# Squares of the attention outputs summed by TensorE instead of by element-wise adds, and fewer keep-warm products while the experts are chosen

## The diff under test

In the score stage the element-wise adds of squares on GpSimd (pairs 1, 2, 5, 6) and on VectorE (pairs 3 and 7) are gone. Instead `sums_pe` runs after each of the eight pairs and accumulates in one PSUM place, which is held from the first pair of a half to its last. The four tiles of squares are used in another order, with the waits that go with it.

In the choice of the experts the keep-warm products are fewer: five in place of sixteen before the count products, six in place of fifteen before the token products. The sixteen behind the list products stay; they are issued at the end of `place` instead of at the start of the next function, which is the same place in TensorE's program.

```diff
--- before.py
+++ after.py
@@ -2070,7 +2070,7 @@
 
 def square_of(p):
 
-    return (p + 3) % 4
+    return 3 if p < 2 else (p - 2) % 4
 
 
 def second_walk(S, table_load=nothing, table=nothing, qk=nothing, qk_hi=nothing, qk_lo=nothing, forget_product=nothing, forget=None, scores=nothing,
@@ -2289,9 +2289,12 @@
                     m.then_inc(*q.up("weighed", p))
 
     def weigh_sums(p):
+        if p % 4 == 0:
+            held["norm", p // 4] = K.bk.hold("mean", "y2", p // 4)
+        s, before = held["norm", p // 4]
+        sums_pe(S, s, before, C.tmp[square_of(p)], ("ssq", "y2", p), T2, [("y2sq", p)], p % 4 == 0, p % 4 == 3)
         if p % 4 == 3:
-            s, before = K.bk.take("mean", "y2", p // 4)
-            sums_pe(S, s, before, C.tmp[square_of(p)], ("ssq", "y2", p), T2, [("y2sums", p)])
+            K.bk.release("mean", "y2", p // 4)
 
     def out(half, t, c):
         out2_pe(S, half, t, c)
@@ -2387,7 +2390,7 @@
         for w in q(("weighed", p), *after("start3")):
             e.wait_ge(*w)
         e.activation(C.y[p // 4][0][:, p % 4, :], s[:, :], ACT.Copy, scale=K.small2[:, 8 + p:9 + p]).then_inc(*q.up("y2h", p))
-        for w in q(*((after("start3"), [("fC", 3)], [("fC", 3)], [("fC", 3), ("forget_rest",)], [("y2sums", 1)])[p] if p < 5 else [("y2sums", p - 3) if p < 7 else ("ssq", "y2", 3)])):
+        for w in q(*((after("start3"), [("ssq", "y2", 0)], [("fC", 3)], [("fC", 3)], [("fC", 3), ("forget_rest",)])[p] if p < 5 else [("ssq", "y2", p - 4)])):
             e.wait_ge(*w)
         e.activation(C.tmp[square_of(p)][:, :], s[:, :], ACT.Square).then_inc(*q.up("y2sq", p))
     second_walk(S, qk_hi=qk_hi, forget=forget(), scores=scores, turn_p=turn_p, weigh=weigh)
@@ -2482,11 +2485,6 @@
             e.wait_ge(*w)
         hi, lo = (y[:, p % 4, :] for y in C.y[p // 4])
         e.scalar_tensor_tensor(lo, K.bank["y2l", p][:, :], K.small2[:, 8 + p:9 + p], hi.bitcast(F32), ALU.mult, ALU.subtract).then_inc(*q.up("y2l", p))
-        if p % 4 == 3:
-            a, b = (C.tmp[square_of(j)][:, :] for j in (p, p - 1))
-            for w in q(("y2sq", p), ("y2sums", p - 1)):
-                e.wait_ge(*w)
-            e.tensor_tensor(a, a, b, ALU.add).then_inc(*q.up("y2sums", p))
 
     def weigh_sums(p):
         if p % 4 == 3:
@@ -2525,11 +2523,6 @@
         e.tensor_scalar(P[:, 0:n], P[:, 0:n], stat[:, c0 + 3:c0 + 4], 0.0, ALU.mult, ALU.add).then_inc(*q.up("normal2", u))
 
     def weigh_sums(p):
-        if p % 4 in (1, 2):
-            a, b = (C.tmp[square_of(j)][:, :] for j in (p, p - 1))
-            for w in q(("y2sq", p), ("y2sq", p - 1) if p % 4 == 1 else ("y2sums", p - 1)):
-                e.wait_ge(*w)
-            e.tensor_tensor(a, a, b, ALU.add).then_inc(*q.up("y2sums", p))
         if p % 4 == 3:
             f = p // 4
             root_pool(S, stat[:, 16 + 8 * f:20 + 8 * f], stat[:, 32 + 8 * f:36 + 8 * f], T2, [("mean", "y2", f)], ("root", "y2", f))
@@ -2723,9 +2716,7 @@
             for w in q(event, *free):
                 e.wait_ge(*w)
             return e.matmul(warm[:, 0:128], K.ones[:, :], K.ones[:, :], start=True, stop=True)
-        for _ in range(4):
-            keep_warm("logitsmm", 3)
-        for step in ("max", "e4_max", "key4", "k1", "other4", "v1", "key1", "k2", "M1", "v2", "key2", "k3"):
+        for step in ("key4", "other4", "key1", "M1", "key2"):
             keep_warm("choose", 3, step)
         s, before = K.bk.hold("at_past")
         at, cnt = s[:, 0:NE * T2], s[:, NE * T2:NE * T2 + NE]
@@ -2737,10 +2728,8 @@
             e.wait_ge(*w)
         e.matmul(cnt, K.ones[:, :], R.A[:, T2 - 1, :], start=False, stop=True, skip_group_check=True)
         e.matmul(at, R.const("tri", 128), flat(R.A), start=False, stop=True, skip_group_check=True).then_inc(*q.up("at"))
-        for step in ("cmp", "nb", "inc", "past", "H2", "G3", "p16b", "MM", "slot", "whole", "hi"):
+        for step in ("cmp", "inc", "H2", "MM", "whole", "here"):
             keep_warm("place", step)
-        for _ in range(4):
-            keep_warm("place", "here")
         n = 2 * T2
         s3, before3 = K.bk.take("tokens")
         for j in range(n):
@@ -2756,8 +2745,11 @@
             m = e.matmul(s3[:, 0:2 * G_ALL], R.ones_at[:, j, :], R.what2[:, j, :, :].rearrange("p w g -> p (w g)"), start=j == 0, stop=j == n - 1)
             if j == n - 1:
                 m.then_inc(*q.up("listmm"))
-        K.warm = lambda: keep_warm("listmm")
+        for i in range(WARM):
+            m = keep_warm("listmm")
+        m.then_inc(*q.up("warm"))
         K.bk.places.append((s, (("place", "H1"), ("place", "many"))))
+        K.bk.release("warm")
     last_walk(S, out=lambda t, c: out2_pe(S, 1, t, c), turn=turn, logits=logits, place=place)
 
 
@@ -3470,10 +3462,6 @@
                 for w in q(("yin", t)):
                     e.wait_ge(*w)
                 e.matmul(held["tail.to_x", t, c][0][:, :], K.ident[:, :], E.yin[t][:, j, 512 * c:512 * c + 512], start=False, stop=False)
-    for i in range(WARM):
-        m = K.warm()
-    m.then_inc(*q.up("warm"))
-    K.bk.release("warm")
     experts_walk(S, "pe", turn_x=turn_x, up=up, turn_up=turn_up, down=down, add=add, add_rows=add_rows)
 
 
```

## The program it belongs to

```python
for layer in range(DEPTH_2):
    h = _rmsnorm(x, attn_norm[layer])
    proj = h @ w_in[layer]
    ...
    o_dil = _rmsnorm(o_dil.reshape(B, T, D_DIL), out_norm_dil[layer])
    o_fox = _rmsnorm(o_fox.reshape(B, T, D_FOX), out_norm_fox[layer])
    x = x + jnp.concatenate([o_dil, o_fox], axis=-1) @ w_out[layer]
    h2 = _rmsnorm(x, ffn_norm[layer]).reshape(B * T, D)
    y = _hierarchical_moe(h2, ...)
    x = x + y.reshape(B, T, D)
...
# in _hierarchical_moe
group_probs = jax.nn.softmax(group_logits, axis=-1)
g1, g_idx = lax.top_k(group_probs, 1)
sel = jnp.take_along_axis(expert_logits, g_idx[:, :, None], axis=1)[:, 0]
top_v, top_i = lax.top_k(sel, TOP_K_IN_GROUP)
```

## The kernel as it stood

| what | before |
|---|---|
| time, median of 3 runs | 1337.34 us (1337.33 to 1342.32) |
| the profiled execution's own time | 1337.34 us |
| its span in the trace | 1335.5 us |
| TensorE busy | 1277.2 us, 96% of the span |
| VectorE, ScalarE, GpSimd busy | 662.2, 524.9, 538.9 us |
| score stage, about | 840 to 1010 us |
| choice and lists, about | 1043 to 1068 us |
| granted TensorE clock, 1044.5 to 1048 us | 0.50 |
| granted TensorE clock, 1052.5 to 1060 us | 1.00 |
| granted TensorE clock, 1062 to 1065 us | 0.50 |
| VectorE add of two squares (L2489) | 0.68 us, twice |
| start of the first product behind the sums at 1010.65 | 1011.46 us |
| longest wait of a score product for y2l (L2264) | 1.39 us |

### Profiler output for the unedited kernel

One profiled execution on the slowest core, in us unless ns is written; L12 is line 12 of the kernel. 1 busy time (PEld: TensorE's weight loads), 2 busy tenths in 40 slices (PEclk: granted clock), 3 DMA queues, 4 the chain that ended last, 5 costly groups with the idle time before them and its releaser, 6 DMA issues. The chain is left out here.

```text
span 1335.5 us, 20477 instructions
## 1 busy us (share of the span) xinstructions
PE 1277.2 (96%) x7788; PEld 925.0 (69%) x7788; DVE 662.2 (50%) x1358; ACT 524.9 (39%) x1121; POOL 538.9 (40%) x552
## 2 busy tenths in 40 slices
PE   7999999999999999999999999999989989989995
PEld 6766777878888878667888987767668933333332
DVE  5555995147741587973774331544454511111125
ACT  4312343357652344434665333655452221111111
POOL 0213698344445446874334521665261101111121
PEclk9999999999999999999999999999999799999998
DMA  9782111140013231022001222221046779999985
GB/s 395 302 295 95 48 47 48 48 158 2 1 48 111 80 117 63 32 79 80 2 1 47 82 95 87 81 102 48 32 158 254 297 291 419 422 419 416 418 346 210
DMA packets 42513, 209.58 MB, mean 157 GB/s; under 512 B 7255, under 2 KB 9687, under 8 KB 33184
## 3 DMA queue, kind: packets, MB, share of 16 engines
q1 hardware_dynamic: 34192, 194.59, 37.5%
q0 software_dynamic: 5760, 10.27, 2.1%
q10 hardware_dynamic: 2448, 3.21, 0.8%
HBM read 201.46 MB, written 17.30 MB: 164 GB/s over the span
## 5 line engine op out<-in xcount | busy, mean ns | idle before, releaser
L438 POOL TENSOR_TENSOR wlo<-raw,whi 128x512 fp32r<-128x512 f32 x102 | 141.3, 1389 | 140.8 <-ACT whi L426 135.8
L3421 PE MATMUL ps<-gu,XT 128*64 128x512 f32 x608 | 135.7, 595 | 8.6 <-DVE XT L3533 5.1
L426 ACT ACTIVATE whi<-raw 128x512 fp32r<-128x512 f32 x124 | 76.8, 629 | 149.1 <-PE ps L881 112.3
L1165 DVE SCALAR_TENSOR_TENSOR z<-glu,small,z 128x798 f32<-128x798 f32 (+1 forms) x120 | 132.5, 1153 | 0.8
L881 PE MATMUL ps<-hxh,whi 128*128 128x512 f32 x304 | 129.3, 425 | 0.5 <-ACT whi L426 0.5
L881 PE MATMUL ps<-hxh,wlo 128*128 128x512 f32 x304 | 120.1, 395 | 2.1 <-POOL wlo L438 2.1
L881 PE MATMUL ps<-hxl,whi 128*128 128x512 f32 x304 | 120.6, 397 | 0.0
L3421 PEld LDWEIGHTS ps<-gu,XT 128*64 128x64 f32 x608 | 45.0, 137 | 86.7 <-issue 75.9
L1708 POOL TENSOR_SCALAR P<-P,stat 128x768 f32<-128x768 f32 (+1 forms) x80 | 65.5, 821 | 72.2 <-DVE stat L1670 71.1
L1617 ACT ACTIVATE P<-ps,stat 128x768 f32<-128x768 f32 (+1 forms) x80 | 65.1, 814 | 59.0 <-DVE stat L1663 58.3
L1663 DVE TENSOR_REDUCE stat<-ps 128x1 f32<-128x768 f32 (+1 forms) x72 | 66.6, 925 | 22.5 <-PE ps L1568 22.2
(11 more groups left out here) (849 smaller groups left out, 3189.2 us busy)
## 6 DMA issues: line engine op xcount, KB each, us to landing
gu<-in_w_gu_dram SPq DMA_DIRECT2D x32, 2048.0 KB, 16.4
raw<-in_w_in_dram SPq DMA_DIRECT2D x66, 512.0 KB, 3.3
dn<-in_w_dn_dram SPq DMA_DIRECT2D x32, 1024.0 KB, 16.5
wgate<-in_w_mod_dram SPq DMA_DIRECT2D x16, 1024.0 KB, 7.8
raw<-in_w_out_dram SPq DMA_DIRECT2D x24, 512.0 KB, 3.2
wmod<-in_w_mod_dram SPq DMA_DIRECT2D x4, 2048.0 KB, 14.9
ybuf<-zero SPq DMA_DIRECT2D x1, 4096.0 KB, 12.7
yin<-ybuf SPq DMA_DIRECT2D x4, 1024.0 KB, 9.4
```

Source lines behind the costliest of these rows:

```text
L426: e.activation(K.hi[i][:, half(h)], K.raw[i % 2][:, half(h)], ACT.Copy).then_inc(*q.up("hi", i, h))
L438: e.tensor_tensor(K.lo[i][:, half(h)], K.raw[i % 2][:, half(h)], K.hi[i][:, half(h)].bitcast(F32), ALU.subtract).then_inc(*q.up("lo", i, h))
L1165: e.scalar_tensor_tensor(o, x, weight, o, ALU.mult, ALU.add).then_inc(*q.up("conv", l, i, j))
L3421: m = e.matmul(s[o, :], x[:, k, o], gu[:, k, :], start=k == 0, stop=k == KT - 1, skip_group_check=True)
```

## Forecast, written ahead of the run

TensorE was taken to set the pace where the change acts. Score stage +4 us and choice of the experts -0.7 us summed to +3.3 us, giving 1340.5 us, range 1334 to 1347 us.

## Measured

Run time went up by 0.66%.

With the change the kernel takes 1351.79 us (median of 7 runs, 1347.55 to 1353.43), the kernel before beside it 1338.25 us (median of 7, 1336.64 to 1342.36). The ratio, 1.0066 with a 95% interval of 1.0045 to 1.0088, rests on more executions (31 of the changed kernel, with a median of 1347.82 us) and is the figure to go by: about 9 us slower. Both kernels spread by some 10 us from one execution to the next, so single profiles are compared here by stages, not by their ends. The profiled execution after took 1345.8 us, with a span of 1343.9 us.

The account below looks back on a forecast made before the run.

Parts of the forecast that it names:

- The score stage: Second block's score stage: six more groups of sums on TensorE, less the credits, make it 4 us longer net.
- The choice of the experts: Choice of the experts: count path gains about 1.7 us, possible half clock is charged 1 us; net -0.7 us.
- the stage behind it: Expert stage: starts later by as much as the sum of the earlier terms, +3.3 us.
- Size of one group: Score stage: one group of eight records moves TensorE's next product by 0.81 us; six groups cost 4.9 us.
- About one of the six may vanish in TensorE's idle 4.5 us: Score stage, 960 to 985 us: about one added group fits TensorE's idle time, leaving about 4 us of cost.
- Free of its adds, GpSimd gives 1.5 us back: Score stage: GpSimd's adds no longer delay the scaling of P, for which TensorE waited; credited 1.5 us.
- The held place costs 1.5 us more of waits: Score stage: mean's PSUM bank held a whole half, one buffer fewer rotates; 1.5 us more waiting allowed.
- The count: Choice of the experts: five keep-warm products instead of sixteen ahead of the count products; path gains about 1.7 us.
- The half clock through the products that make the token numbers and lists: Choice of the experts: with fewer products the clock may stay at half through count, token and list products; charged 1 us.
- The sixteen products of the end stay the same work: End of the choice of the experts: the last sixteen keep-warm products remain the same work; no cost was charged.

## Review

### Why the prediction was wrong

The prediction was 1340.5 us, 3.3 us more than before, with 1347 us as the upper bound. The change costs 0.66% (interval 0.45 to 0.88%), about 9 us. The direction was right, and the failure lies in three places. The score stage was put at +4 us, with credits for idle time and for a freer GpSimd that did not appear; in the profile it grew by 6.3 us (from the first to the eighth pair's weighing, the products of P with v, 148.89 us, before 142.56). The choice of the experts was put at -0.7 us, with a gain read from one execution's clock; it grew by 1.8 us. And the stage behind it was to be as long as before; it grew by 1.7 us.

**The main cause is the six groups of sums (one-column products) put on TensorE in the score stage, where TensorE has almost no gaps.** With the score-stage part of the change alone the kernel took 1343.83 us against 1337.27 (by all executions 0.39% more, interval 0.17 to 0.61%). With the same groups run twice it was 1.11% slower (0.73 to 1.49%). In the profiles the stretch from the first to the eighth pair's weighing is 142.6 to 143.8 us long in all five kernels without these sums, 148.9 to 151.8 in all four with them, and 161.5 with them twice. Of the 9.9 us by which the profile of the change is longer from the first weighing on, 6.3 lie there.

**How large their share is stays open.** Alone they cost 0.39%, but the other two parts of the change without them cost 0.46% (0.30 to 0.63%), which leaves 0.20% of the 0.66% for the sums. The sums are the largest of the three parts, as fewer keep-warm products alone cost 0.13% and the move of the last sixteen alone 0.12%, but the two others together may weigh as much.

**Size of one group: right, a little low.** The prediction took 0.81 us from the group that was there before; the added groups delay the next product by 0.92 us at the full clock (868.32 to 869.24 us).

**"About one of the six may vanish in TensorE's idle 4.5 us": failed.** TensorE idles in that stretch mostly because it waits for the scaled P, and work put before the wait shortens it only if the releaser doesn't move as well. After the change 4.6 of 25 us were idle, and the longest wait for P was 1.41 us, before 1.43. From 955 to 1030 us all waits for P fell from 3.2 to 2.4 us, but those for y2l, the low halves of the attention outputs, rose from 1.4 to 2.1. With the PSUM place held and no sum added the waits for P were 2.6 us and those for y2l 2.8, so the small gain at P needs neither the sums nor the missing adds.

**"Free of its adds, GpSimd gives 1.5 us back": failed, for the same reason.** GpSimd itself waits for VectorE's row statistics there. Before the change it idled 0.32 us between an add and the next scaling of P; without the add it idled 2.00 us before the same scaling. The scaling that ends TensorE's longest wait had 1.52 us of idle time before it in both (GpSimd's timeline before, then after):

```profile
971.98 1.39 POOL L2525 TENSOR_SCALAR P<-P,stat 128x512 f32<-128x512 f32 x2 [0.32 <-DVE stat L2471]
979.39 0.93 POOL L2525 TENSOR_SCALAR P<-P,stat 128x256 f32<-128x256 f32 x2 [1.52 <-DVE stat L2471]
```

```profile
975.24 1.40 POOL L2523 TENSOR_SCALAR P<-P,stat 128x512 f32<-128x512 f32 x2 [2.00 <-DVE stat L2474]
982.66 0.93 POOL L2523 TENSOR_SCALAR P<-P,stat 128x256 f32<-128x256 f32 x2 [1.52 <-DVE stat L2474]
```

No run removed the adds alone; this rests on these rows.

**"The held place costs 1.5 us more of waits": about right.** With a place held and nothing else changed the stage was 1.2 us longer (143.78 us) and the kernel's time the same (ratio 1.0001, 0.9982 to 1.002).

**Not in the prediction: the clock at the end of the score stage.** TensorE was busy for 2.57 of 4 us from 976 to 980 us in the kernel before, and the granted clock then read 0.77 and 0.80 in the next two stretches of 4 us. With the whole change it was busy for 2.57 us from 980 to 984 us, and the clock then read 0.52 and 0.62, so the drop was longer (clock by stretch before, then after):

```profile
976.00:980.00 4.00, 2.57 (x23) 1.62 (x20) 2.64 (x8) 3.01 (x9) 2.48 (x4) 1.00 0.25 80
980.00:984.00 4.00, 3.98 (x16) 2.51 (x17) 1.14 (x5) 2.83 (x8) 2.37 (x3) 0.77 0.54 182
984.00:988.00 4.00, 4.00 (x16) 3.17 (x15) 3.34 (x11) 1.09 (x4) 1.62 (x3) 0.80 0.57 179
```

```profile
980.00:984.00 4.00, 2.57 (x22) 1.47 (x18) 3.37 (x12) 2.28 (x6) 2.07 (x3) 1.00 0.43 134
984.00:988.00 4.00, 3.62 (x17) 2.69 (x16) 0.79 (x2) 3.34 (x9) 2.51 (x2) 0.52 0.42 132
988.00:992.00 4.00, 4.00 (x13) 3.24 (x14) 2.96 (x11) 1.00 (x4) 1.15 (x2) 0.62 0.58 182
```

A group of sums in the drop takes 1.86 us instead of the 0.92 us at the full clock. From the fifth to the eighth pair three added groups cost 2.9 us in the profile of the change and 4.5 us with the sums alone, of which 2.8 us would be the groups at the full clock. How long a drop lasts changes from run to run: that stretch was 64.84 to 67.82 us long in the four kernels with the same sums. The Trainium skill, "TensorE: Matmul & The Clock Gate", section "What's actually happening", says that the gate sets the rate by how busy the engine has been and judges in windows that run freely, so that the point of a change depends on where the work falls. The traces agree that it moves: with the same sixteen keep-warm products in front of the count products the clock was full throughout in three profiles and at half for a part in three.

**The choice of the experts: forecast -0.7 us, found +1.8 us in the profile.** Three steps lie behind that.

- The count (of tokens per expert) was to come 1.7 us sooner, with five products in the queue in place of sixteen. It did against the profile before (from the third block's logits to the last count product 9.65 us, before 11.52). But that profile had caught the clock at half there. In three other profiles with all sixteen products the clock was full, and the same stretch took 9.17 or 9.18 us; in the remaining two, at half for a shorter time, 9.91 and 10.00. With five it was 9.64 or 9.65 in all four profiles, at half. So the gain was taken from one execution's clock, and against a warm queue there is none.
- The half clock through the products that make the token numbers and lists was charged at 1 us. The direction was right and the size low: from the first token product to the first gather it takes 4.75 or 4.76 us in all four profiles with fewer products and 3.09 or 3.10 in all six others, thus 1.65 us, and the list products cost 1.1 us more (3.68 in place of 2.58 us in the profile before, and of 1.99 us where the clock was full).
- "The sixteen products of the end stay the same work" was true, and overlooked who waits for them. The stage mark behind the placing function keeps TensorE's newest event. With the sixteen issued inside that function it names the last of them, and GpSimd's zeroing of `xg`, the buffer of the second gather, waits for that mark: 6.16 us in the profile of the change, where they run at half, 2.25 us with the move alone, where they run at full. In the profile of the change the gather behind it lands later, TensorE waits 0.91 us for it, and the second transposition is 10.30 us behind the first, before 9.33. Behind that the clock fell once more (0.79 from 1084 to 1092 us), and the third transposition came 10.98 us after the second, before 9.39, which is nearly all of the remaining +1.7 us of the profile. That the wait made the clock fall is not shown: with both changes in the choice and no sums TensorE waited 1.52 us at the same place and the clock stayed full.

With both of these parts and no sums the kernel was 0.46% slower (0.30 to 0.63%); with fewer products alone 0.13% (-0.08 to 0.35%), with the move alone 0.12% (-0.08 to 0.33%). **What also stays open** is whether the two reinforce each other. The profiles show a way for it: fewer products leave the clock at half, and at half the products that the zeroing waits for take 6.1 us in place of 3.84. But the sums and the move with all keep-warm products kept took 0.61% (0.36 to 0.86%), where such an effect would have left 0.5% or less, and the intervals are too wide to decide.

### What to carry to other kernels

Small products on the engine that sets the pace can cost far more than their size suggests: here 0.9 us for a group with one column per product. An element-wise add on an engine that itself waits was the cheaper place, and idle time of the pacing engine that is a wait for another engine's result is no room for more work. Before crediting a shorter queue, look at which clock the profile had in that stretch, since a second profile of the same code may show another one. When an instruction moves across a stage mark, list who waits for the mark, even if its own engine's order does not change.

### What the runs showed of the hardware

- Ten profiles of nearly equal code had the granted clock at half or full in the same stretch. All four with five and six keep-warm products had it at half through the choice of the experts; of the six with sixteen and fifteen, three had it at half for a part of the first group (11.52, 10.00 and 9.91 us from the third block's logits to the last count product) and three at full (9.17 or 9.18 us), and all six had it at full for the token products.
- Keeping the clock full during the choice gave back part of its gain. Where the sixteen last products ran at full they took 3.84 us, and TensorE then waited 0.8 to 2.3 us for the first gather. Behind a wait of 1.8 to 2.3 us (three profiles) the clock fell in the first expert's products: 32 of their records took 9.91 us with the held place, 9.82 with the sums alone and 8.47 with the move, in place of 7.09 us in the profile before. Behind 1.49 us (the sums and the move) and 0.81 us (the sums twice) they took 7.09.
- Executions of one kernel differ by some 5 us through the clock in code far ahead of the change: 0.91 from 440 to 480 us in the three profiles whose first weighing came at 864 to 866 us, 1.00 in the seven where it came at 858 to 861.
- A group of eight records of one-column sums takes 0.90 to 0.92 us of TensorE's time at the full clock, against 0.23 us from one 512-column product of the projections to the next.
